# S5 stage: out-projection tail by token tile, masks on ScalarE and earlier on GpSimd, skip and low half on GpSimd, row-tiled turns, gated units in the stage's tail

**Profiler page.** One profiled execution on the slowest core, in us unless ns is written; L12 is line 12 of the kernel. 1 busy time (PEld: TensorE's weight loads), 2 busy tenths in 40 slices (PEclk: granted clock), 3 DMA queues, 4 the chain that ended last, 5 costly groups with the idle time before them and its releaser, 6 DMA issues.

```text
span 1003.8 us, 14476 instructions
## 1 busy us (share of the span) xinstructions
PE 976.4 (97%) x5754; PEld 808.7 (81%) x5754; DVE 596.8 (59%) x732; ACT 485.1 (48%) x688; POOL 238.2 (24%) x307
## 2 busy tenths in 40 slices
PE   7999999888899999999999999999999999999997
PEld 6888888777788888888888888888887788888886
DVE  4767755859766555554565555554566465555544
ACT  6544444423265544544463444543457464444442
POOL 4999989779300000000000000000050000000000
PEclk9999999959999999999999999999999999999999
DMA  9766666600056566666656666666661256566651
GB/s 339 232 187 187 187 191 182 197 2 4 23 173 191 186 186 188 190 195 185 202 176 188 189 186 183 187 182 195 184 184 62 86 172 187 186 188 189 184 173 42
DMA packets 48035, 169.33 MB, mean 169 GB/s; under 512 B 5984, under 2 KB 5984, under 8 KB 47968
## 3 DMA queue, kind: packets, MB, share of 16 engines
q1 hardware_dynamic: 47232, 167.80, 55.0%
q10 hardware_dynamic: 736, 0.60, 0.2%
HBM read 167.33 MB, written 1.05 MB: 168 GB/s over the span
## 4 chain that ended last, share of the span: by engine, by line
PE 92%; POOL 2%; DVE 2%; issue 1%; ACT 1%; DMA 1%; SPq 0%; POOLq 0%; DVEq 0%; ACTq 0%
PE ps L1053 88%; PE ps L1064 2%; POOL w_bd L477 1%; DMA h<-in_x 1%; PE ps L1077 1%; PE ps L1194 1%; POOL c_bd L488 1%; PE ps L1286 1%; PE ps L1090 0%; PE ps L1258 0%; DVE scan L968 0%; ACT act_out L669 0%; ACT w_hi L545 0%; POOL decay L495 0%; PE ps L1313 0%
## 5 line engine op out<-in xcount | busy, mean ns | idle before, releaser
L783 DVE TENSOR_TENSOR w_lo<-raw,w_hi 128x1024 fp32r<-128x1024 f32 x311 | 406.1, 1309 | 276.3 <-ACT w_hi L545 275.7
L545 ACT ACTIVATE w_hi<-raw 128x1024 fp32r<-128x1024 f32 x311 | 328.4, 1058 | 274.0 <-PE ps L1053 271.7
L1053 PE MATMUL ps<-w_hi,x_hi 128*128 128x512 f32 x896 | 355.6, 397 | 4.3 <-DVE w_lo L783 4.2
L1053 PE MATMUL ps<-w_hi,x_lo 128*128 128x512 f32 x896 | 350.2, 391 | 0.0
L1053 PE MATMUL ps<-w_lo,x_hi 128*128 128x512 f32 x896 | 349.7, 390 | 0.0
L1053 PEld LDWEIGHTS ps<-w_hi,x_hi 128*128 128x128 f32 x896 | 169.0, 189 | 39.5 <-DVE w_lo L783 5.0
L1053 PEld LDWEIGHTS ps<-w_hi,x_lo 128*128 128x128 f32 x896 | 168.7, 188 | 36.1
L1053 PEld LDWEIGHTS ps<-w_lo,x_hi 128*128 128x128 f32 x896 | 169.2, 189 | 33.6
L1053 PE MATMUL ps<-w_hi,hid_hi 128*128 128x512 f32 x352 | 137.6, 391 | 0.0
L1053 PE MATMUL ps<-w_hi,hid_lo 128*128 128x512 f32 x352 | 137.0, 389 | 0.0
L1053 PE MATMUL ps<-w_lo,hid_hi 128*128 128x512 f32 x352 | 137.0, 389 | 0.0
(11 more groups left out here) (129 smaller groups left out, 664.6 us busy)
## 6 DMA issues: line engine op xcount, KB each, us to landing
raw<-in_in SPq DMA_DIRECT2D x175, 512.0 KB, 4.1
raw<-in_out SPq DMA_DIRECT2D x88, 512.0 KB, 3.6
raw<-in_glu SPq DMA_DIRECT2D x16, 512.0 KB, 3.8
raw<-in_k SPq DMA_DIRECT2D x8, 512.0 KB, 4.5
raw<-in_v SPq DMA_DIRECT2D x8, 512.0 KB, 4.4
raw<-in_q SPq DMA_DIRECT2D x8, 512.0 KB, 4.3
raw<-in_o SPq DMA_DIRECT2D x8, 512.0 KB, 4.1
xt<-in_xt SPq DMA_DIRECT2D x4, 256.0 KB, 6.1
```

The lines of the kernel that those rows point to most:

```text
L545: act.activation(w_hi[:, gu % WS, :], raw[:, gu % RAW, :], ACT.Copy)\
L783: dve.tensor_tensor(w_lo[:, gu % WS, :], raw[:, gu % RAW, :], w_hi[:, gu % WS, :].bitcast(F32), ALU.subtract)\
L1053: return pe.matmul(o, w, x, start=start, stop=stop, skip_group_check=True)
```

**Old kernel.**

| what | before |
|---|---|
| median of three runs | 1003.34 us |
| profiled execution: its time, its span | 1005.62 us, 1003.8 us |
| busy share PE, DVE, ACT, POOL | 97%, 59%, 48%, 24% |
| chain that ended last, by engine | PE 92%, POOL 2%, DVE 2%, issue 1%, ACT 1%, DMA 1% |
| its largest shares by line | PE ps L1053 88%, PE ps L1064 2%, POOL w_bd L477 1%, POOL c_bd L488 1% |
| slice 10 of 40 (226 to 251 us), TensorE clock granted | 0.5 of full (slices 1 to 8 and 11 to 40: 0.9 or more) |
| slices 9 to 11, DMA busy | 0.0, 0.0, 0.0 of 16 engines |

**Reference program.**

```python
for layer in range(DEPTH):                                   # DEPTH = 2
    ...
    h = h + 0.5 * swiglu(rmsnorm(h, ffn1_norm[layer]), ffn1_w_in[layer], ffn1_w_out[layer])
    hn = rmsnorm(h, mix_norm[layer])
    if layer < N_A_LAYERS:
        h = h + s5_mixer(hn, ...)
    ...
def s5_mixer(u, a_re, a_im, b_re, b_im, c_re, c_im, d_skip, log_step, w_glu):
    # 64 groups of 16 channels, 64 complex states each
    dt = jnp.exp(log_step)[:, None]
    lr = jnp.exp(ar * dt) * jnp.cos(ai * dt); li = jnp.exp(ar * dt) * jnp.sin(ai * dt)
    ...
    bu_re = jnp.einsum('blgj,gpj->blgp', ug, bbr); bu_im = jnp.einsum('blgj,gpj->blgp', ug, bbi)
    _, _, xr, xi = lax.associative_scan(combine, (a_r, a_i, bu_re, bu_im), axis=1)
    y = jnp.einsum('blgp,gjp->blgj', xr, c_re) - jnp.einsum('blgp,gjp->blgj', xi, c_im)
    y = y.reshape(bsz, seq_len, D_MODEL) + d_skip * uf
    z = jax.nn.gelu(y)
    za, zb = jnp.split(z @ w_glu, 2, axis=-1)
    return za * jax.nn.sigmoid(zb)
```

**Change tried.** The last four units of phase 1 are run first for token tile 0 and then for token tile 1; VectorE takes the squares and the mean of each token tile and GpSimd its root, and the norm and the turns of `hn` go by token tile. VectorE computes the second half of the tables `rotc` and `rots`, one step beside each of six units of phase 1. GpSimd makes `w2_bd` of tiles 0 and 1, `c_bd` of tiles 0 to 2 and `decay` of tiles 0 and 1 beside phase 1; ScalarE makes `w2_bd` of the other tiles. GpSimd adds the skip and makes the low half. Each 128 x 128 turn of `prepare` becomes two turns of 64 rows, into two banks; `w2_t` has three slots and `k_t` eight. The first four units of phase 2 are issued inside the S5 stage, two of them between the two output parts of the last tile. Buffers are placed anew in SBUF.

```diff
+        LATE = (1, FINAL)
+        SPLIT_IN_S5 = ((2, 0, 0), (2, 0, 1))
...
+        def left(p, b):
+            return WS if p.n in LATE and b == p.blocks - 1 else 0
...
 @block.gpsimd
-            while w < CH:
+            while w < CH // 2:
...
-            pool.wait_ge(unit_used, phases[1].unit0 + phases[1].units)
-            for d in range(DT):
...
+            for d in range(DT):
+                tt(skip_eye[:, d, :], eye[:, :], skip[:, d:d + 1].broadcast_to([P, 32]), ALU.mult)
+            for d in range(2):
+                if d:
+                    mask_c(1)
+                    pool.wait_ge(turns_done, 2)
+                pool.memset(decay(d)[:, :, :, 0:1].rearrange("p g r c -> p (g r) c"), 0.0)\
+                    .then_inc(decay_ready, 1)
+                make_decay(d)
+                mask_c(2 * d)
+            pool.wait_ge(unit_used, phases[1].unit0 + phases[1].units - WS)
+            mask_w(0)
+            mask_w(1)
+            for q in range(TT):
+                pool.wait_ge(mix_mean, q + 1)
+                pool.tensor_tensor(rs[:, q:q + 1], end_ms[:, 1, q:q + 1], mhalf[:, q:q + 1], ALU.pow)\
+                    .then_inc(mix_rs, 1)
+            add_skip(0)
+            add_skip(1)
+            for d in range(DT):
+                if d + 2 < DT:
+                    if d >= 1:
+                        pool.wait_ge(y_done, d)
+                        mask_c(d + 2)
+                    pool.wait_ge(st_ready, 2 * (d + 1))
+                    make_decay(d + 2)
+                if d >= 1:
+                    low_z(d - 1)
+                if d + 2 < DT:
+                    add_skip(d + 2)
+            low_z(DT - 1)
...
 @block.scalar
+            def mask_w(d):
+                act.wait_ge(prep_done, d - 1)
+                act.wait_ge(k_done, d - 1)
+                for g in range(2):
+                    cols = slice(S5_J * g, S5_J * g + S5_J)
+                    for r in range(2):
+                        act.activation(w2_bd[:, d % 2, r, :, :, cols],
+                                       w2[:, r, :, PPT * d:PPT * d + PPT, :], ACT.Copy,
+                                       scale=half[:, g:g + 1]).then_inc(w_masked, 1)
...
             prep_copy(0)
+            prep_copy(1)
             for d in range(DT):
                 input_tile(d)
             k_copy(0)
-            prep_copy(1)
+            mask_w(2)
             k_copy(1)
             for d in range(DT):
                 if d + 2 < DT:
                     prep_copy(d + 2)
+                if d + 3 < DT:
+                    mask_w(d + 3)
                 if d >= 1:
                     gelu(d - 1)
...
 @block.vector
+                        if n == 1 and b == 1 and 1 <= j <= len(last_turn):
+                            last_turn[j - 1]()
...
+                def first(a, i, k):
+                    if k == 0:
+                        dve.wait_ge(pool_step, made["half"])
+                    link(dve.tensor_tensor(part[k], (rotc, rots)[a][:, :, low], b[i], ALU.mult))
...
+            for q in range(TT):
+                block_done(p, 1, q)
+                dve.scalar_tensor_tensor(h[:, q, right], ps[:, bank(p.block0 + 1, q), :], 0.5,
+                                         h[:, q, right], ALU.mult, ALU.add).then_inc(drained, 1)
+                dve.wait_ge(drained, p.drained0 + TT + q + 1)
+                link(dve.tensor_tensor_reduce(out=prod[:, :, 0, :], in0=halved(h[:, q, right]),
...
+                dve.wait_ge(mix_rs, q + 1)
+                for c in range(2):
                     dve.tensor_scalar(hn[:, q, NB * c:NB * c + NB], h[:, q, NB * c:NB * c + NB],
                                       rs[:, q:q + 1], None, ALU.mult).then_inc(hn_ready, 1)
+                for i in range(LEAD):
+                    if (q == 0) == (i == 0):
+                        split(phases[2].unit0 + i)
...
-                    scan_tile(d)
-                    add_skip(d)
-                if d >= 2:
-                    low_x(prod[:, 0, d % 2, :], (x_hi[0], x_lo[0]), d - 2)
+            for d in range(DT):
+                if d >= 1:
+                    dve.wait_ge(st_ready, 2 * d)
+                scan_tile(d)
...
 @block.tensor
-                for r, at in ((0, TA), (1, TB)):
+                for r in range(2):
                     for t in range(STEP):
-                        last = pe.transpose(ps[:, at, t * P:t * P + P],
-                                            w2_bd[:, b, r, t, :, :].rearrange("p g j -> p (g j)"),
-                                            ident[:, :])
+                        a = (STEP * r + t) * HP
+                        for g in range(2):
+                            rows = slice(HP * g, HP * g + HP)
+                            last = pe.transpose(ps[:, prep_bank(d) + g, a:a + HP],
+                                                w2_bd[rows, d % 2, r, t, :, :]
+                                                .rearrange("p g j -> p (g j)"), ident[rows, rows])
...
+            prepare(0)
+            turn_hn(0)
+            prepare(1)
+            turn_hn(1)
             chunk_inputs(0)
             prepare_k(0)
-            prepare(1)
             prepare_k(1)
             for d in range(DT):
                 if d + 1 < DT:
                     chunk_inputs(d + 1)
                 if d + 2 < DT:
                     prepare(d + 2)
-                outputs(d)
+                direct_outputs(d)
+                if d == DT - 1:
+                    pe.wait_ge(v_read, DT)
+                    unit(phases[2], 0, 0)
+                    unit(phases[2], 0, 1)
+                state_outputs(d)
                 if d + 2 < DT:
                     prepare_k(d + 2)
+            unit(phases[2], 0, 2)
+            unit(phases[2], 0, 3)
             dense(2, False)
```

More of the change, by code:

```diff
@@ L18 @@
 P = 128
+HP = P // 2
 TOK = 256
@@ L46 @@
 WARM = 13
-SMALLS = 27
-BD_STEPS = 11
+SMALLS = 25
+W2_SLOTS = 3
 NEG = -1e30
@@ L134, in trunk @@
         with ExitStack() as area:
-            w2_bd = sb("w2_bd", [P, 2, 2, STEP, PPT, 32], F32, area)
[L136 to L140, removed]
+            with ExitStack() as inner:
+                hn = sb("hn", [P, TT, D], F32, inner)
+            rot_in = sb("rot_in", [P, PPT, 2, CH], F32, area)
+            scan = sb("scan", [P, PPT, 2, CH], F32, area)
+            states = sb("states", [P, 2, PPT, 2, CH], F32, area)
+            k_t = sb("k_t", [P, DT, STEP, 32], F32, area)
+            u = sb("u", [P, DT, TOK], F32, area)
+            rot_a = sb("rot_a", [P, PPT, 2, CH], F32, area)
+            w2_bd = sb("w2_bd", [P, 2, 2, STEP, PPT, 32], F32, area)
             rot_b = sb("rot_b", [P, PPT, 2, CH], F32, area)
+            w2_t = sb("w2_t", [P, W2_SLOTS, 2, STEP, P], F32, area)
         with ExitStack() as area:
@@ L162, in trunk @@
             with ExitStack() as inner:
[L163 to L166, removed]
+                c_late = sb("c_late", [P, 2, PPT, STEP + 1, 32], F32, inner)
+                decay_odd = sb("decay_odd", [P, PPT, 2, CH], F32, inner)
         x1_hi = sb("x1_hi", [P, DT, TOK], F32R)
@@ L187, in trunk, with c_bd, decay, prep_bank @@
         HN_BANK = (4, 5, 6, 7)
+        LATE = (1, FINAL)
+        SPLIT_IN_S5 = ((2, 0, 0), (2, 0, 1))
+        def c_bd(d):
+            return c_late if d % 3 == 2 else c_early[:, d % 3]
+        def decay(d):
+            return decay_odd if d % 2 else decay_even
+        def prep_bank(d):
+            return 2 * d if d < 2 else TA
+        def k_bank(d):
+            return TB if d == 1 else TA
+        def left(p, b):
+            return WS if p.n in LATE and b == p.blocks - 1 else 0
         def bank(gb, tok):
@@ L228, in trunk @@
         u_ready = sem("u_ready")
-        bd_ready = sem("bd_ready")
+        c_ready = sem("c_ready")
+        decay_ready = sem("decay_ready")
+        w_ready = sem("w_ready")
+        w_masked = sem("w_masked")
+        turns_done = sem("turns_done")
+        mix_mean = sem("mix_mean")
+        mix_rs = sem("mix_rs")
         prep_done = sem("prep_done")
@@ L281, in trunk @@
         sq_at, total = {}, 0
-        for n, parts in ((None, 2), (1, 2), (2, 4), (4, 2), (8, 2), (10, 2), (12, 2)):
+        for n, parts in ((None, 2), (1, 1), (2, 4), (4, 2), (8, 2), (10, 2), (12, 1)):
             total += TT * parts
@@ L372, in _ @@
             (A_RE, A_IM, LS, DTM, XA, TH, KK, RR, COS, MAG, SIN, HALF, LR, LI, NR, DEN, FR, FI,
-             T1, T2, PR, PI, QR, QI, MAG4, UR, UI) = range(27)
+             T1, T2, PR, PI, QR, QI, MAG4) = range(SMALLS)
+            UR, UI = TH, KK
             def s(i):
@@ L439, in _ @@
                      t(2), t(3))
+            made["w2"] = steps[0]
             for k in range(1, STEP + 1):
@@ L460, in _, with mask_c @@
                      b(cur[0]), b(cur[1]), part(0), part(1))
-                if 2 * w < CH:
-                    cmul(s(nxt[0]), s(nxt[1]), s(cur[0]), s(cur[1]), s(cur[0]), s(cur[1]),
-                         s(T1), s(T2))
```

(91 more changed lines are left out.)

86 lines of the change are left out of this document (52 added, 34 removed).

**Estimate beforehand.** TensorE (5.9 us a tile) and VectorE (5.45) bound the S5 stage; eight tiles at 5.8, an earlier start and two gated units done early save 21 us, 18 after the clock: 985.3 us, range 979.5 to 992.

**Outcome.** Change in run time: -0.95%.

The changed kernel takes 993.58 us (median of four runs, 992.95 to 993.67) against 1003.15 us before: 0.9905 of it, 95% interval 0.9881 to 0.9929, or 9.6 us faster. The profiled execution took 993.64 us with a span of 991.8 us. The spans of the two profiled executions differ by 12.0 us and not by 9.6, because the one of before lay 2.5 us above its median.

The account below looks back on a forecast made before the run.

Parts of the forecast that it names:

- a saving of 21 us: S5 stage, between dense work and gated projection: the change would save 21 us of a 73 us gap, before the clock.
- 5.8 us a tile: Tiles of the S5 stage: each takes 5.8 us, so eight take 46 us from the first chunk inputs' end.
- VectorE's chain of 5.45 us: S5 stage: floor of 5.45 us for one tile on VectorE, with nothing else between.
- TensorE's 5.9: S5 stage: floor of 5.9 us for TensorE's own work on one tile at full clock.
- 3 us for the clock: Start of the S5 stage: low clock lengthens two or three tiles by 3 to 6 us, cutting the saving to 18.
- A start 1 to 4 us earlier: Start of the S5 stage: first chunk inputs end at 205 to 208 us instead of 209.0, token tile 0's norm hidden.
- Two gated units won in full: End of the S5 stage: two gated units, some 5.4 us, are already done by the last tile's outputs at 254.
- its 4.5 us ahead: End of the S5 stage: last states ready at about 253, gated projection starting in effect at 248.5.
- The way to the other side: Phase 1: VectorE's table steps wait for GpSimd, TensorE starves, masks come late: 1008 us; chance of any slowdown 0.02.

**Why the forecast had the sign right and was twice too hopeful.**

**What made the kernel faster.** The change gained 9.6 us (1003.15 to 993.58), mainly because GpSimd no longer makes all the masks of every tile inside the S5 stage. With the input masks of tiles 2 to 7 given back to GpSimd alone, the kernel took 999.97 us (0.9961 of before instead of 0.9905): 6.4 of the 9.6 us hang on ScalarE making them. The first three of the eight tiles went from 24.6 to 18.2 us with the change and came back only to 20.7 in that run, which lost most at a later tile that waited 4.78 us for GpSimd; what the masks made ahead of the stage and the new order of its start gave the first tiles is not separated. The second source is the tail: with the four units of the gated projection taken out of the stage again, the time was 997.08 us, and the trace shows a wait of 3.73 us for the last states that the units had filled. By difference the rest of the change, the norm by token tile, the turns of 64 rows and the skip and low half on GpSimd, gained little together, though the parts need not add up; of these only the low half was taken back on its own, and without its move the kernel took 991.24 us, no more than with it.

**The forecast** was 985.3 us, within 979.5 to 992: a saving of 21 us less 3 for the clock. The saving was about half. That the waits for GpSimd's masks and the wait for the last states were on the path was right; what failed is the price of the tiles, and smaller parts of the clock and the tail. Its terms, one by one:

- *5.8 us a tile.* The forecast took each of the eight tiles at 5.8 us, between VectorE's chain of 5.45 us and TensorE's 5.9, and put GpSimd's work beside VectorE at nothing. This is the step that failed most. The tiles took 6.5 us on average (first rotation at 209.49, last states at 261.24). The 5.45 us for VectorE's chain had been read at the last tile of before (261.11 to 266.56), when GpSimd had already finished, at 258.7. At 240.21 and 246.73, with GpSimd busy, tiles began 6.5 us apart in the same trace, of which the skip and the low half were 0.7 (239.52 to 240.21). The forecast took those off as if their new engine ran beside VectorE for free. With GpSimd's work inside the tile loop cut to a few elements each, which leaves out part of the computation, the eight tiles took 44.8 us; with all of it and the clock at 1.00 too, in the runs with the skip products moved and with throwaway products, 49.3 and 49.6. So GpSimd's work beside VectorE costs some 4.5 us, by one execution of each. With the low half given back to VectorE the tiles were not longer but 1.3 us shorter.
- *3 us for the clock.* That TensorE would start the stage's products at the low clock was right, but 3 us was the low end of the 3 to 6 that the forecast itself named. With 15 throwaway products in TensorE's waits at the stage's start, the granted clock stayed at 1.00 from 203.8 to 219 us, where it had been 0.50, and the time fell by a further 4.8 us to 988.83 (0.9833 of before).
- *A start 1 to 4 us earlier.* The first chunk inputs were to end at 205 to 208 us; they ended at 209.4, and before at 209.0. Counted from the last dense product's start they ended after 11.5 us, 12.5 before; the forecast had 8.5 to 11.5. The low clock took 1.7 us in these products alone. The hidden norm of token tile 0 was not hidden: its mean was there at 194.9, but its root came at 198.5 to 199.0, behind eight masks in GpSimd's queue. Moving the skip products out of GpSimd's way ahead of the root did not help, since the masks that took their place ran at a fifth of their speed beside VectorE's table steps (2.54 us against 0.53). The root ahead of the input masks was not tried.
- *Two gated units won in full.* The forecast counted two units of the gated projection, 5.4 us, as done before the last outputs. From the last states to the first turn of the gated phase the forecast came to 10.2 us (its 4.5 us ahead, and 14.7 us from the gated start to that turn as before); it took 12.8, and 11.3 in the run with throwaway products, where the clock held. Only the wait that the units fill counts. The last outputs, due at 261.2, stood behind them until 264.7.
- *The way to the other side*, 1008 us with VectorE's table steps starving TensorE of low halves in phase 1, did not come: from 20.5 us to the last dense product the traces show no wait of TensorE, before or after.

Beyond what the forecast had put in for them, the clock took about 1.8 us, the tiles at full clock 2.9 (49.3 against eight times 5.8) and the tail at full clock 1.1: some 5.8 of the 8.3 us by which it missed. The other 2.5 are as much as the profiled execution of before, from which the terms were read, lay above its median; that this excess lay in the stage is not shown.

**What to carry to other kernels.**

Before work is moved off a busy VectorE onto an idle GpSimd, read VectorE's durations where GpSimd is busy, not where it has finished: the price is in the rows of the engine that stays (here a scan of 1.22 or of 1.77 us). Small waits of TensorE cost more than their length when its clock falls behind them, and throwaway products in those waits can pay: here waits of 2.6 us in all stood ahead of 15 us at the low clock, and 15 such products gained 4.8 us. Work put into a wait is worth the wait, not the work, and an urgent short instruction should not queue behind masks that nobody needs yet.

**What the runs showed of the hardware.**

VectorE and GpSimd slow each other by operand, not evenly. In the changed kernel VectorE's rotations that read PSUM and one table took 0.68 or 0.69 us throughout, whatever GpSimd did; the scan (1.22 to 1.77 us), the rotations of the scanned tile (0.68 to 1.22) and the sums (0.41 to 0.95), which read two tiles in SBUF, did not keep to one time. GpSimd's mask of 128x320 took 0.53 us alone and, with the skip products moved, 2.54 us beside VectorE's alternating table steps and low halves, one mask for every 2.5 us pair of them.

The Trainium skill, page "SBUF — State Buffer", section "Who interferes with whom", says that a VectorE instruction with two SBUF inputs contends with a GpSimd instruction that reads SBUF, and that the order of issue decides which of the two blocks. The traces agree: a low half of 0.73 us that began 0.04 us ahead of a scan lengthened that scan by 0.55 us, and the rotations with one SBUF input kept their time.

In the changed kernel the granted clock fell to the lower level, 0.50 or 1.2 GHz, behind waits of TensorE of 0.60 and 1.12 us: the turns of 64 rows at 201.83 took 1.12 us, those at 198.29 still 0.71. Yet it stayed at 1.00, 2.4 GHz, behind 0.68, 1.12 and 1.29 us in the profiled execution with the skip products moved, and the mean clock of that kernel's other four executions was lower (0.989 or 0.990 against 0.997). So the length of the waits alone does not decide it here, and the runs do not show what does.

The Trainium skill, page "TensorE: Matmul & The Clock Gate", section "What's actually happening", calls the low clock the default that activity lifts. The run with throwaway products bears that out: with 15 products added and one wait of 1.07 us left at the start, the clock held.
